# One attention step more between the scores and what is made of them: exp, transposes and value products moved in the queues of a hybrid encoder block

## The chip, the cores and the metric

The kernel runs on the 8 cores of one Trainium2 chip, one copy of the same program on each, and no core talks to another. A core has TensorE (PE: matmuls and transposes, into PSUM), VectorE (DVE), ScalarE (ACT), GpSimd (POOL) and SyncE (SP, which here only starts DMAs). Each engine works through its own queue of instructions in the order in which they were written, and waits at the head of that queue for semaphores that the others count up. The metric is the device time of the slowest core in microseconds. The kernel before took 1398.33 us, the median of 3 runs (1398.2 to 1398.8).

## The reference

The input is x of 2 sequences by 4096 tokens by 2048 channels, through one block:

```python
h = rms_norm(x, attn_norm_w)
q, k, v, gate_b, gate_c, u = split(h @ w_in)      # 1024, 256, 256, 1024, 1024, 1024 columns
attn = banded_attention(q, k, v, sinks)           # 8 query heads, 2 key heads of 128, |t-s| <= 128,
                                                  # distance penalty, a sink logit in the softmax
conv = gate_b * dwconv3(gate_c * u)               # three taps along the tokens
x = x + concat(rms_norm(attn), rms_norm(conv)) @ w_out
h = rms_norm(x, ffn_norm_w)
x = x + (silu(dwconv3(h @ w_gate)) * (h @ w_up)) @ w_down
return rms_norm(x, final_norm_w)
```

In the attention, each block of 128 queries meets three blocks of 128 keys. Its scores get a penalty by distance, the softmax runs over those 384 scores and one sink, and the probabilities multiply the values.

## The kernel before

Each core takes 1024 tokens of one sequence and a halo of 129 on either side. Everything is held transposed, channels along the partitions. The program has these stages: x comes in and keys and values are projected for all 1282 tokens; then a loop of `NSEG` = 96 steps, which is the stage of this change; the output projection (`out_mm`, L608); 44 chunks of the feed-forward part (gate L672, up L692, down L712 and, for the last group, L751); the final norm.

**The loop of 96 steps.** At step x TensorE computes one segment of the input projection (`seg`, L553: 16 matmuls into one of four PSUM banks, 342 or 343 columns wide). Three segments make one block of 128 output channels: blocks 0 to 7 are the query heads, and from block 8 (step 24) on, u, gate_c and gate_b of one conv group follow each other, so that a conv group takes 9 steps. The same loop carries the attention, which starts at step `AO` = 8 and takes one of `NATT` = 66 units (a head and a block of 128 queries, or, twice, the two last query columns of four heads) per step. A unit n goes through:

1. TensorE: `scores(n)` (L572), into bank 4 or 5 by turns.
2. VectorE: `score_min(n)`: adds the penalty (L1027) into one of two buffers `sb`; at edges of the band also the mask (L1033) and a copy of the sink (L1025); then the minimum (L1035).
3. ScalarE: `exp_scores(n)` (L817), from `sb` into one of two buffers `pf`, with the sum.
4. VectorE: `reciprocal(n)` (L1043).
5. GpSimd: `probabilities(n)` (L442), `pf` times the reciprocal, into one of three buffers `pn`.
6. TensorE: `turn(n)` (L581), three transposes into bank 6.
7. ScalarE: `turned_out(n)` (L826), bank 6 into one of two buffers `pt`.
8. TensorE: `mix_values(n)` (L596), three matmuls into bank 7.
9. ScalarE: `values_out(n)` (L840 and L842), bank 7 scaled and squared.

In which step each piece stands is written into every engine's loop. With s the step of `scores(n)`, before the change: the minimum and the exp stand in step s, the reciprocal and the probabilities in step s+1, the transposes and the copy `turned_out` in step s+3, the value products and `values_out` in step s+4. Bank 6 and bank 7 exist once: `turn(n)` waits for `turned_out(n-1)` (semaphore `ptc`), `mix_values(n)` for `values_out(n-1)` (`ave`). `score_min(n)` waits for the exp of unit n-2 (`s_exp`), as `sb` has two buffers, and `exp_scores(n)` for `probabilities(n-2)` (`pn`), as `pf` has two. `seg(x)` waits until the segment of step x-4 has left its bank (`seg_ev`).

**The conv work in the same queues.** I call the place in a conv group its phase, (x-24) mod 9. VectorE takes each segment out of its bank with one instruction (`seg_out`: L993, L1001, L1005 or L1009) in the step after it was computed. In phase 6 ScalarE computes the middle tap (`middle_tap`, L848) and VectorE after it the first tap (L1058); in phase 7 VectorE does the last tap (L1063) in place of `seg_out`, in phase 8 the scaling by the row's norm (L1068), then the two segments left over, and in the next step the third (the three L1009). ScalarE squares and scales the three thirds of the result (`conv_out`, L854 and L855): two in phase 0, after that step's exp, one in phase 1.

GpSimd also starts the loads of the weights (L405, L413), in every third step ahead of that step's `probabilities`.

Of the kernel before, what the change touches and what calls it, by code (L numbers as in the profile page):

```python
# [6 lines left out]
BF16 = mybir.dt.bfloat16  # L7
# [45 lines left out]
R1SQ = YCV + 4104  # L53
PBUF = R2 + 16452
PN = PBUF + 3080
PT = PN + 2304
BIAS2 = PT + 1536
Q9 = BIAS2 + 1032
BIAST = Q9 + 32
# [32 lines left out]
NATT = 66  # L92
NL = 258
AO = 8
# [72 lines left out]
class Mem:  # L167


    def __init__(self, arena, ps):  # L170
        self.arena = arena
        self.ps = ps
        cv = self.view
# [28 lines left out]
        self.q9 = cv(Q9, [2, 8], BF16)  # L202
        self.pf = [cv(PBUF, [385], F32), cv(PBUF + 1540, [385], F32)]
        self.sb = [cv(SBUF, [385], F32), cv(SBUF + 1540, [385], F32)]
        self.pn = [cv(PN + 768 * i, [384], BF16) for i in range(3)]
        self.pt = [cv(PT, [3, 128], BF16), cv(PT + 768, [3, 128], BF16)]
        self.biasT = cv(BIAST, [8, 384], BF16)
        self.kmask = cv(KMASK, [260], BF16)
# [187 lines left out]
def pool_program(e, dt, m, s):  # L396
# [40 lines left out]
    def probabilities(n):  # L437
        hq, i, nq, nk = att(n)
        e.wait_ge(s.rcp, n + 1)
        if n >= 3:  # L440
            e.wait_ge(s.t_mm, n - 2)
        e.tensor_scalar_mul(out=m.pn[n % 3][0:nq, 0:nk], in0=m.pf[n % 2][0:nq, 0:nk],  # L442
                            scalar1=m.st[0:nq, ST_RCP + n % 3:ST_RCP + n % 3 + 1]).then_inc(s.pn, 1)

    for i in range(4, 12):
# [4 lines left out]
    for x in range(3, NSEG + 1):  # L450
        if x % 3 == 0:
            i = 11 + x // 3
            if i < 36:
                load_win(i)
            else:
                load_wo(i - 36)
        if 0 <= x - AO - 1 < NATT:
            probabilities(x - AO - 1)
    for dc in range(8, 16):
        load_wo(dc)  # L460
    for h in range(6):
# [37 lines left out]
def pe_program(e, m, s):  # L499
# [75 lines left out]
    def turn(n):  # L575
        hq, i, nq, nk = att(n)
        e.wait_ge(s.pn, n + 1)
        if n >= 1:
            e.wait_ge(s.ptc, n)
        for kb in range(3):  # L580
            ins = e.transpose(out=m.psb(6)[:, kb, 0:nq], in_=m.pn[n % 3][0:nq, 128 * kb:128 * kb + 128],  # L581
                              identity=m.ident[0:nq, 0:nq])
        ins.then_inc(s.t_mm, 1)

# [31 lines left out]
    for x in range(NSEG):  # L616
        if 0 <= x - AO < NATT:
            scores(x - AO)
        if 0 <= x - AO - 3 < NATT:
            turn(x - AO - 3)  # L620
        if 0 <= x - AO - 4 < NATT:
            mix_values(x - AO - 4)
        if x == NATT + AO + 5:
            e.wait_ge(s.ave, 2 * NATT)
            for k in range(3):
                column_sums(0, k, 4 + k)
        if x == 1:
            x_sums()
        seg(x)
# [16 lines left out]
    for kc in range(8, 16):  # L646
        e.wait_ge(s.mixn, kc + 1)
        for dc in range(2):
            for k in range(3):
                ins = out_mm(dc, kc, k)  # L650
# [124 lines left out]
def act_program(e, m, s):  # L775
# [92 lines left out]
    for x in range(NSEG + 1):  # L868
        if x == AO - 2:
            v_scaled()  # L870
        if 0 <= x - AO - 3 < NATT:
            turned_out(x - AO - 3)
        if 0 <= x - AO - 4 < NATT:
            values_out(x - AO - 4)
        if 0 <= x - AO < NATT:
            exp_scores(x - AO)
        if x == NATT + AO + 6:
            e.wait_ge(s.st_mm, 3)
            e.activation(out=m.rstdbc[:, 0, :].rearrange("p (a b) -> p a b", a=3, b=SEG), in_=m.thirds(4, 0, SEG), func=AF.Ln,
                         scale=1.0 / 1024, bias=m.epsT).then_inc(s.st_ln, 1)  # L880
            e.wait_ge(s.st_ln, 1)
            e.activation(out=m.rstdbc[:, 0, :], in_=m.rstdbc[:, 0, :], func=AF.Exp, scale=-0.5).then_inc(s.st_ln, 1)
        if x > 24 and (x - 24) % 9 == 0:
            conv_out((x - 24) // 9 - 1, 0)
            conv_out((x - 24) // 9 - 1, 1)
        if x > 25 and (x - 24) % 9 == 1 or x == NSEG:
            conv_out((x - 24) // 9 - 1, 2)
        if x >= 24 and (x - 24) % 9 == 6:
            middle_tap((x - 24) // 9)
    for k, bk in enumerate((7, 3, 2)):  # L890
        e.wait_ge(s.st_mm, 3 + k + 1)
        e.activation(out=m.rstdbc[:, 1, SEG * k:SEG * (k + 1)], in_=ps[:, bk * 512:bk * 512 + SEG], func=AF.Ln,
# [69 lines left out]
def dve_program(e, m, s):  # L962
# [126 lines left out]
    for x in range(NSEG + 1):  # L1089
        ph = (x - 24) % 9  # L1090
        conv = x >= 24
        if x >= 1 and not (conv and ph >= 7):
            seg_out(x - 1)
        if x == 4:
            for g in range(2):
                e.tensor_tensor(out=m.kT[:, g, 0:EXT], in0=m.kraw[:, g, :], in1=m.r1bc[:, 0:EXT], op=ALU.mult).then_inc(s.kn, 1)
        if x in (12, 24):
            g = x // 12 - 1
            e.wait_ge(s.seg_ev, x)
            e.tensor_copy(out=m.q9[:, g, :].rearrange("p (a b) -> p a b", a=4, b=2), in_=m.qT[:, 4 * g:4 * g + 4, 1024:1026]).then_inc(s.q9, 1)  # L1100
        if x == 5:
            token_scales()
        if 0 <= x - AO < NATT:
            score_min(x - AO)
        if 0 <= x - AO - 1 < NATT:
            reciprocal(x - AO - 1)
        if conv and x < NSEG and ph == 6:
            first_tap((x - 24) // 9)
        if conv and ph == 7:
            last_tap((x - 24) // 9)  # L1110
        if conv and ph == 8:
            row_scale((x - 24) // 9)
            seg_out(x - 2)
            seg_out(x - 1)
        c = x - (NATT + AO + 7)
        if 0 <= c < 8:
            if c == 0:
                e.wait_ge(s.st_ln, 2)
                e.wait_ge(s.ave, 2 * NATT)
            norm_mix(0, c)  # L1120
# [181 lines left out]
```

## Time and profile before

| | |
|---|---|
| median of 3 runs | 1398.33 us (1398.2 to 1398.8) |
| the profiled execution, its own time | 1396.92 us |
| its span, slowest core (4) | 1395.9 us (the other cores 1394.3 to 1395.3) |
| TensorE busy in the span | 1353.0 us, 97% |
| VectorE, ScalarE, GpSimd busy | 644.4, 354.4, 207.5 us (46%, 25%, 15%) |
| share of the chain that ended last | PE 88%, DVE 4%, issue 3%, DMA 2%, ACT 2% |
| TensorE's granted clock, mean of core 4 | 0.995 |

The span runs from a core's first to its last instruction; the execution's own time is a microsecond longer. Busy time is the sum over an engine's instructions. The idle time that a row of the trace shows in brackets stands ahead of the row's instruction on its own engine, with the one that ended it behind the arrow.

### The profile page before, as it was taken

What the parts mean: (1) busy time and instruction counts of PE and PEld (TensorE: products, weight loads), DVE (VectorE), ACT (ScalarE), POOL (GpSimd) and SP (SyncE); (2) the same over time, 40 slices, a digit from 0 to 9 for tenths busy, and PEclk for the clock granted to TensorE, in tenths of its full rate; (3) what the DMA queues carried; (4) which work ended last, traced back from release to release, by engine and by line L of the source; (5) the groups of instructions that cost most, each with busy time, mean ns of one, the idle gap of its engine ahead of it and who ended that gap; (6) DMA issues with size and microseconds to landing.
All of it is one profiled execution on the core that took longest, in us unless ns stands there. A gap on an engine that the chain in (4) does not pass through costs nothing.

```text
span 1395.9 us, 21823 instructions; the slowest of 8 cores (1394.3 to 1395.9 us)
## 1 busy us (share of the span) xinstructions
PE 1353.0 (97%) x8373; PEld 794.4 (57%) x8442; DVE 644.4 (46%) x984; ACT 354.4 (25%) x666; POOL 207.5 (15%) x262
## 2 busy tenths in 40 slices
PE   5999998999999999999999999999999999999997
PEld 3667666666666555554455554445555445555467
DVE  4566667645533444443234444224444323444446
ACT  4645655632233311110011111001111000111233
POOL 1125545510010000000000000000000000100142
PEclk9999999999999999999999999999999999999999
DMA  9793332334973744443445443427444333961005
GB/s 222 197 156 63 60 62 47 62 62 99 249 130 52 124 81 76 75 76 57 83 62 102 76 76 61 76 49 117 76 76 76 56 70 65 164 106 31 0 36 207
DMA packets 34645, 126.21 MB, mean 90 GB/s; under 512 B 3944, under 2 KB 4208, under 8 KB 32496
## 3 DMA queue, kind: packets, MB, share of 16 engines
q0 software_dynamic: 23504, 97.37, 42.3%
q1 hardware_dynamic: 11040, 27.45, 5.9%
q8 instruction: 69, 1.13, 0.3%
q14 instruction: 32, 0.26, 0.1%
HBM read 213.78 MB, written 8.39 MB: 159 GB/s over the span
## 4 chain that ended last, share of the span: by engine, by line
PE 88%; DVE 4%; issue 3%; DMA 2%; ACT 2%; SPq 0%; DVEq 0%; ACTq 0%
PE ps L672 22%; PE ps L692 21%; PE ps L712 16%; PE ps L553 12%; PE ps L608 8%; PE ps L751 5%; DMA arena<-xB 1%; DMA arena<-xA 1%; DVE arena L1027 1%; PE ps L529 1%; PE ps L518 1%; PE ps L596 1%; PE ps L581 1%; PE ps L602 0%; DVE arena L1068 0%
## 5 line engine op out<-in xcount | busy, mean ns | idle before, releaser
L672 PE MATMUL ps<-arena 128*128 128x342 bf16 x2112 | 317.2, 308 | 0.0
L692 PE MATMUL ps<-arena 128*128 128x512 bf16 x1364 | 303.8, 379 | 2.5 <-issue 0.2
L672 PEld LDWEIGHTS ps<-arena 128*128 128x128 bf16 x2112 | 205.9, 97 | 110.3
L553 PE MATMUL ps<-arena 128*128 128x342 bf16 (+1 forms) x1536 | 235.7, 308 | 0.1
L692 PEld LDWEIGHTS ps<-arena 128*128 128x128 bf16 x1408 | 137.3, 98 | 163.0 <-issue 0.5
L712 PE MATMUL ps<-arena 128*128 128x512 bf16 x1035 | 227.3, 379 | 1.1
L921 ACT ACTIVATE arena<-arena 128x1024 f32<-128x1024 f32 x44 | 54.6, 1242 | 605.6 <-DVE arena L1148 605.6
L553 PEld LDWEIGHTS ps<-arena 128*128 128x128 bf16 x1536 | 146.1, 97 | 69.0 <-issue 0.4
L712 PEld LDWEIGHTS ps<-arena 128*128 128x128 bf16 x1056 | 103.3, 98 | 124.6
L1171 DVE TENSOR_TENSOR arena<-ps,arena 128x512 f32<-128x512 f32 x96 | 66.5, 693 | 156.4 <-PE ps L712 151.3
L608 PE MATMUL ps<-arena 128*128 128x342 bf16 x768 | 113.9, 308 | 1.5 <-DVE arena L1130 1.0
L442 POOL TENSOR_SCALAR arena<-arena 128x384 bf16<-128x384 f32 (+1 forms) x66 | 89.4, 1354 | 92.8 <-DVE arena L1043 91.3
L1147 DVE TENSOR_TENSOR arena<-ps,arena 128x1 f32<-128x1 f32 x44 | 7.0, 158 | 203.4 <-PE ps L672 203.0
L608 PEld LDWEIGHTS ps<-arena 128*128 128x128 bf16 x768 | 74.3, 97 | 40.8 <-issue 3.5
L1151 DVE SCALAR_TENSOR_TENSOR arena<-arena 128x1024 f32<-128x1024 f32 x44 | 56.6, 1285 | 63.3 <-ACT arena L921 63.3
L1157 DVE TENSOR_TENSOR arena<-arena 128x1024 f32<-128x1024 f32 x44 | 53.9, 1226 | 56.4 <-ACT arena L924 56.4
L751 PE MATMUL ps<-arena 128*128 128x128 bf16 (+2 forms) x700 | 77.5, 272 | 0.6 <-DVE arena L1162 0.4
L924 ACT ACTIVATE arena<-arena 128x1024 f32<-128x1024 f32 x44 | 46.5, 1057 | 123.5 <-DVE arena L1154 123.5
L421 POOL DMA_DIRECT2D arena<-w_gate x44 | 23.3, 530 | 322.3 <-PE ps L672 314.8
L751 PEld LDWEIGHTS ps<-arena 128*128 128x128 bf16 x704 | 54.3, 98 | 24.4 <-issue 1.5
L421 POOL DMA_DIRECT2D arena<-w_up x44 | 23.3, 530 | 264.2 <-PE ps L692 264.2
L1154 DVE SCALAR_TENSOR_TENSOR arena<-arena 128x1024 f32<-128x1024 f32 x44 | 56.5, 1285 | 4.6
(109 smaller groups left out, 1005.5 us busy)
## 6 DMA issues: line engine op xcount, KB each, us to landing
arena<-w_gate POOLq DMA_DIRECT2D x44, 512.0 KB, 6.3
arena<-w_up POOLq DMA_DIRECT2D x44, 512.0 KB, 6.3
arena<-w_down POOLq DMA_DIRECT2D x16, 1408.0 KB, 12.6
arena<-w_in POOLq DMA_DIRECT2D x32, 512.0 KB, 6.3
arena<-xT SPq DMA_DIRECT2D x16, 513.0 KB, 17.8
arena<-w_out POOLq DMA_DIRECT2D x16, 512.0 KB, 6.5
arena<-xB SPq DMA_DIRECT2D x16, 321.0 KB, 17.4
arena<-xA SPq DMA_DIRECT2D x16, 320.0 KB, 15.9
```

The source lines that it names most:

```text
L442: e.tensor_scalar_mul(out=m.pn[n % 3][0:nq, 0:nk], in0=m.pf[n % 2][0:nq, 0:nk], scalar1=m.st[0:nq, ST_RCP + n % 3:ST_RCP + n % 3 + 1]).the ...
L553: ins = e.matmul(ps[:, bk * 512:bk * 512 + n], lhsT=m.wob[:, (b + 4) % 8, kc, :], rhs=m.h1T[:, kc, c0:c0 + n], start=(kc == 0), stop=(kc = ...
L608: return e.matmul(ps[:, bk * 512:bk * 512 + SEG], lhsT=m.wob[:, (36 + dc) % 8, kc, :], rhs=m.mixT[:, kc, k * SEG:(k + 1) * SEG], start=(kc ...
L672: ins = e.matmul(ps[:, (GATE_BANK + k) * 512:(GATE_BANK + k) * 512 + SEG], lhsT=m.gub[:, sl, kc, :], rhs=m.h2T[:, kc, SEG * k:SEG * (k + 1 ...
L692: ins = e.matmul(ps[:, off:off + w], lhsT=m.gub[:, sl, kc, :], rhs=m.h2T[:, kc, cc:cc + w], start=(kc == 0), stop=(kc == 15))
L712: ins = e.matmul(ps[:, bk * 512:(bk + 1) * 512], lhsT=m.wdb[k % 2][:, kc, f0:f0 + 128], rhs=m.actb[ab][:, kc, half * 512:(half + 1) * 512] ...
L751: ins = e.matmul(ps[:, bk * 512 + q * nt:bk * 512 + (q + 1) * nt], lhsT=m.wdb[b][:, kc, f0:f0 + 128], rhs=m.actb[ab][:, kc, t0:t0 + nt], s ...
L921: e.activation(out=m.abuf, in_=m.gbuf[:, 1:1025], func=AF.Identity, scale=par[:, P_FW1 + c:P_FW1 + c + 1], bias=par[:, P_FB + c:P_FB + c + ...
L1151: e.scalar_tensor_tensor(out=a, in0=g[:, 0:1024], scalar=par[:, P_FW0 + c:P_FW0 + c + 1], in1=a, op0=ALU.mult, op1=ALU.add).then_inc(s.f2, 1)
L1154: e.scalar_tensor_tensor(out=a, in0=g[:, 2:1026], scalar=par[:, P_FW2 + c:P_FW2 + c + 1], in1=a, op0=ALU.mult, op1=ALU.add).then_inc(s.f2, 1)
L1157: e.tensor_tensor(out=a, in0=a, in1=m.r2bc[:, 0:1024], op=ALU.mult).then_inc(s.f2, 1)
L1171: e.tensor_tensor(out=xr, in0=ps[:, bk * 512:(bk + 1) * 512], in1=xr, op=ALU.add).then_inc(s.dn_add, 1)
```

## The change

The exp of unit n moves from step s to step s+1 on ScalarE, and within the step it now stands behind the middle tap as well as behind the copies `turned_out` and `values_out`. The reciprocal moves to s+2 and stands ahead of that step's minimum instead of behind it. The probabilities move to s+2, the transposes and `turned_out` to s+4, the value products and `values_out` to s+5. `pn` has four buffers instead of three. What closes the attention (column sums, their logarithm, the scaling of `mixT`) moves by one step. No instruction is added or removed that computes something.

```diff
-        self.pn = [cv(PN + 768 * i, [384], BF16) for i in range(3)]
+        self.pn = [cv(PN + 768 * i, [384], BF16) for i in range(4)]
...
     def probabilities(n):
         hq, i, nq, nk = att(n)
         e.wait_ge(s.rcp, n + 1)
-        if n >= 3:
-            e.wait_ge(s.t_mm, n - 2)
-        e.tensor_scalar_mul(out=m.pn[n % 3][0:nq, 0:nk], in0=m.pf[n % 2][0:nq, 0:nk],
+        if n >= 4:
+            e.wait_ge(s.t_mm, n - 3)
+        e.tensor_scalar_mul(out=m.pn[n % 4][0:nq, 0:nk], in0=m.pf[n % 2][0:nq, 0:nk],
...
-        if 0 <= x - AO - 1 < NATT:
-            probabilities(x - AO - 1)
+        if 0 <= x - AO - 2 < NATT:
+            probabilities(x - AO - 2)
...
         if 0 <= x - AO < NATT:
             scores(x - AO)
-        if 0 <= x - AO - 3 < NATT:
-            turn(x - AO - 3)
         if 0 <= x - AO - 4 < NATT:
-            mix_values(x - AO - 4)
-        if x == NATT + AO + 5:
+            turn(x - AO - 4)
+        if 0 <= x - AO - 5 < NATT:
+            mix_values(x - AO - 5)
+        if x == NATT + AO + 6:
...
-        if 0 <= x - AO - 3 < NATT:
-            turned_out(x - AO - 3)
         if 0 <= x - AO - 4 < NATT:
-            values_out(x - AO - 4)
-        if 0 <= x - AO < NATT:
-            exp_scores(x - AO)
-        if x == NATT + AO + 6:
+            turned_out(x - AO - 4)
+        if 0 <= x - AO - 5 < NATT:
+            values_out(x - AO - 5)
+        if x >= 24 and (x - 24) % 9 == 6:
+            middle_tap((x - 24) // 9)
+        if 0 <= x - AO - 1 < NATT:
+            exp_scores(x - AO - 1)
+        if x == NATT + AO + 7:
...
-        if x >= 24 and (x - 24) % 9 == 6:
-            middle_tap((x - 24) // 9)
...
+        if 0 <= x - AO - 2 < NATT:
+            reciprocal(x - AO - 2)
         if 0 <= x - AO < NATT:
             score_min(x - AO)
-        if 0 <= x - AO - 1 < NATT:
-            reciprocal(x - AO - 1)
...
-        c = x - (NATT + AO + 7)
+        c = x - (NATT + AO + 8)
```

How this moves the queues is seen best at step 30, phase 6 of the first conv group. ScalarE's queue there before, from the end of the copies of step 30 to the exp of step 31 (L842 is the square of `values_out`, L817 the exp, L848 the middle tap, L826 `turned_out`, L840 the scaling of `values_out`):

```order
L842 ACTIVATE arena<-ps 128x128
L817 ACTIVATE arena<-arena 128x385
L848 ACTIVATE arena<-arena 128x1026
L826 ACTIVATE arena<-ps 128x384
L840 ACTIVATE arena<-ps,arena 128x128
L842 ACTIVATE arena<-ps 128x128
L817 ACTIVATE arena<-arena 128x385
```

The same stretch of ScalarE's queue after the change:

```order
L842 ACTIVATE arena<-ps 128x128
L848 ACTIVATE arena<-arena 128x1026
L817 ACTIVATE arena<-arena 128x385
L826 ACTIVATE arena<-ps 128x384
L840 ACTIVATE arena<-ps,arena 128x128
L842 ACTIVATE arena<-ps 128x128
L817 ACTIVATE arena<-arena 128x385
```

The middle tap has moved ahead of the exp, and each exp in the second listing is that of the unit before the one that stood there.

VectorE's queue in steps 30 and 31 before (L1005 takes out a segment, L1027 adds the penalty, L1033 the mask, L1035 is the minimum, L1043 the reciprocal, L1058 and L1063 are the first and the last tap):

```order
L1005 TENSOR_TENSOR arena<-ps,arena 128x343
L1027 TENSOR_TENSOR arena<-ps,arena 128x384
L1035 TENSOR_SCALAR arena<-arena 128x385
L1043 RECIPROCAL arena<-arena 128x1
L1058 SCALAR_TENSOR_TENSOR arena<-arena 128x1026
L1027 TENSOR_TENSOR arena<-ps,arena 128x384
L1033 TENSOR_TENSOR arena<-arena 128x127
L1035 TENSOR_SCALAR arena<-arena 128x385
L1043 RECIPROCAL arena<-arena 128x1
L1063 SCALAR_TENSOR_TENSOR arena<-arena 128x1026
```

The same two steps of VectorE's queue after the change:

```order
L1005 TENSOR_TENSOR arena<-ps,arena 128x343
L1043 RECIPROCAL arena<-arena 128x1
L1027 TENSOR_TENSOR arena<-ps,arena 128x384
L1035 TENSOR_SCALAR arena<-arena 128x385
L1058 SCALAR_TENSOR_TENSOR arena<-arena 128x1026
L1043 RECIPROCAL arena<-arena 128x1
L1027 TENSOR_TENSOR arena<-ps,arena 128x384
L1033 TENSOR_TENSOR arena<-arena 128x127
L1035 TENSOR_SCALAR arena<-arena 128x385
L1063 SCALAR_TENSOR_TENSOR arena<-arena 128x1026
```

The reciprocal has moved from behind the minimum (and so from right ahead of a tap) to ahead of the penalty, and it is that of the unit before the one it was.

## Rows read from the trace of the kernel before

**Rows 1.** Spans and granted clock of the cores, the slowest core.

```profile
core 4: 1395.9 us, clock 0.995
```

**Rows 2.** Waits of TensorE, whole span: who waited for whom, total us, times, longest.

```profile
PE ps L581 <- POOL arena L442: 5.6, 5, 1.5
PE ps L581 <- ACT arena L826: 5.0, 5, 1.5
```

**Rows 3.** Windows: stretch, its length, busy us and instructions by engine, clock, DMA.

```profile
144.00:284.00 140.00, 128.94 (x1017) 87.21 (x1016) 93.05 (x265) 86.00 (x260) 71.07 (x60) 1.00 0.34 57
284.00:345.00 61.00, 61.00 (x433) 40.83 (x430) 31.58 (x41) 17.29 (x38) 6.05 (x10) 1.00 0.39 69
```

**Rows 4.** Timeline, TensorE's L572 (start us, us, what): steps 30, 33 to 36, 38, 39, 73.

```profile
144.56 0.33 PE L572 MATMUL ps<-arena 128*128 128x384 bf16 x1
...
153.04 0.33 PE L572 MATMUL ps<-arena 128*128 128x384 bf16 x1
...
157.05 0.33 PE L572 MATMUL ps<-arena 128*128 128x384 bf16 x1
...
159.89 0.32 PE L572 MATMUL ps<-arena 128*128 128x384 bf16 x1
...
164.65 0.33 PE L572 MATMUL ps<-arena 128*128 128x384 bf16 x1
...
170.34 0.32 PE L572 MATMUL ps<-arena 128*128 128x384 bf16 x1
...
173.18 0.33 PE L572 MATMUL ps<-arena 128*128 128x384 bf16 x1
...
281.24 0.28 PE L572 MATMUL ps<-arena 128*8 128x258 bf16 x1
```

**Rows 5.** Timeline of steps 30 to 35, all engines, the chain around the taps.

```profile
146.11 0.56 DVE L1035 TENSOR_SCALAR_CACHE_REDUCE arena<-arena 128x385 f32<-128x385 f32 x1
...
146.82 0.62 ACT L817 ACTIVATE arena<-arena 128x385 f32<-128x385 f32 x1 [0.69 <-DVE arena L1035]
...
147.43 1.23 ACT L848 ACTIVATE arena<-arena 128x1026 f32<-128x1026 f32 x1
...
148.78 1.29 DVE L1058 SCALAR_TENSOR_TENSOR arena<-arena 128x1026 f32<-128x1026 f32 x1 [2.03 <-ACT arena L848]
...
151.61 1.27 DVE L1063 SCALAR_TENSOR_TENSOR arena<-arena 128x1026 f32<-128x1026 f32 x1
...
151.92 2.07 POOL L442 TENSOR_SCALAR arena<-arena 128x384 bf16<-128x384 f32 x1 [3.70 <-DVE arena L1043]
...
153.51 0.30 DVE L1033 TENSOR_TENSOR arena<-arena 128x129 f32<-128x129 f32 x1
...
154.25 0.33 PE L581 MATMUL ps<-arena 128*128 128x128 bf16 x3 [0.88 <-POOL arena L442]
...
154.49 1.21 DVE L1068 TENSOR_TENSOR arena<-arena 128x1026 f32<-128x1026 f32 x1
...
155.80 1.36 DVE L1009 TENSOR_TENSOR arena<-ps,arena 128x342 f32<-128x342 f32 x3
...
158.79 0.62 ACT L817 ACTIVATE arena<-arena 128x385 f32<-128x385 f32 x1 [2.63 <-DVE arena L1035]
...
161.10 0.47 ACT L826 ACTIVATE arena<-ps 128x384 bf16<-128x384 bf16 x1
...
161.72 0.33 PE L581 MATMUL ps<-arena 128*128 128x128 bf16 x3 [1.50 <-ACT arena L826]
```

**Rows 6.** Timeline of step 38, one without conv work.

```profile
170.98 0.49 ACT L826 ACTIVATE arena<-ps 128x384 bf16<-128x384 bf16 x1 [0.62 <-PE ps L581]
171.04 0.55 DVE L1027 TENSOR_TENSOR arena<-ps,arena 128x384 f32<-128x384 f32 x1
...
171.71 0.56 DVE L1035 TENSOR_SCALAR_CACHE_REDUCE arena<-arena 128x385 f32<-128x385 f32 x1
...
172.57 1.24 POOL L442 TENSOR_SCALAR arena<-arena 128x384 bf16<-128x384 f32 x1 [1.53 <-DVE arena L1043]
```

More of the change, by code:

```diff
@@ L55 @@
 PN = PBUF + 3080
-PT = PN + 2304
+PT = PN + 3072
 BIAS2 = PT + 1536
@@ L580, in turn @@
         for kb in range(3):
-            ins = e.transpose(out=m.psb(6)[:, kb, 0:nq], in_=m.pn[n % 3][0:nq, 128 * kb:128 * kb + 128],
+            ins = e.transpose(out=m.psb(6)[:, kb, 0:nq], in_=m.pn[n % 4][0:nq, 128 * kb:128 * kb + 128],
                               identity=m.ident[0:nq, 0:nq])
```

## The prediction, made before the changed kernel ran

> **What bounds the kernel now.** I read the span and TensorE's share first. The slowest core has a span of 1395.9 us [rows 1], and the page gives TensorE 97% of it, so only time that TensorE stands still, or work taken off it, can move the result. The change takes no work off it. Second, the list of TensorE's waits, because it says what the change could remove at most. In the loop of 96 steps two kinds stand out, both ahead of the transposes L581: five waits for GpSimd's probabilities, 5.6 us, and five for ScalarE's copy out of bank 6, 5.0 us [rows 2]. Third, the windows: from 144 to 284 us TensorE is busy for 128.94 of 140.00 us, and right behind, from 284 to 345 us, for 61.00 of 61.00 [rows 3]. The holes are in the stretch where attention and conv groups share the loop, and nowhere after it.
>
> The idle times understate the loss, since a stop also costs the start of the weight loads and of the pipeline. I take the loss from the distance between the scores matmuls, one per step. A step without a stop takes 173.18 - 170.34 = 2.84 us. In the first group the steps 33 and 35 take 157.05 - 153.04 = 4.01 and 164.65 - 159.89 = 4.76, which is 1.17 and 1.92 too much. From step 30 to step 73 it is 281.24 - 144.56 = 136.68 us over 43 distances, against 43 x 2.84 = 122.12: **14.56 us too much** [rows 4], in five groups, some 2.9 each.
>
> Fourth, the timeline of one group, for the cause [rows 5]. In step 30 (start 144.56) the minimum starts at 146.11, the exp waits for it until 146.82, the middle tap stands behind the exp and starts at 147.43, and VectorE, idle for 2.03 us, begins the first tap at 148.78. That puts VectorE 4.22 us behind the start of its step with the two taps and the row scaling still to come. Two things follow. The probabilities that start at 151.92 come late, take 2.07 instead of 1.24 us [rows 5, 6], end at 153.99, and the transposes of step 33 wait for them until 154.25. And the exp of step 33 waits 2.63 us for its minimum, until 158.79; four conv copies stand behind it, so `turned_out` comes at 161.10 and the transposes of step 35 at 161.72, 1.50 us late.
>
> **The change, part by part, in one group.** I count from the start of step 30; steps start at 0, 2.84, 5.68, 8.52, 11.36, 14.20, 17.04 if nothing stops TensorE.
>
> A quiet step gives the offsets, against its start at 170.34 [rows 4, 6]: `turned_out` +0.64, penalty +0.70, minimum +1.37 to about +1.93, probabilities +2.23 to +3.47. The two parts of `values_out` follow `turned_out`; ScalarE is free at about +1.56 (the end of L842, from 0.49, 0.36 and 0.28 us that overlap by a tenth each).
>
> *Middle tap.* It needs only VectorE's `seg_out` of that step, done at about +0.8. It starts at 1.56 instead of 2.87 (147.43 - 144.56), ends at 2.79, and the first tap starts 0.12 later as it does now, at 2.91 instead of 4.22 (148.78 - 144.56). Gain 1.3 us of VectorE's delay.
>
> *Exp one step later.* The exp of unit n now finds its minimum long done. ScalarE is no longer stopped by VectorE, so in step 33 (start 8.52) the exp of the unit before runs at about 10.1, where now it starts at 158.79 - 144.56 = 14.23. The exp and the four conv copies take 161.10 - 158.79 = 2.31 us [rows 5], so `turned_out` of step 34 comes at about 12.4 plus the wait for the second `seg_out`, at most 12.5, and ends by 13.0. The transposes of step 35 want it at 14.36. **The five waits for ScalarE go, with 1.4 us to spare.** Next in its queue is the exp of step 34, at about 13.3; it needs a minimum that VectorE ends at about 13.2 (below), then the last conv copies end near 15.0, and `turned_out` of step 35 ends at 15.5 against 17.2 wanted.
>
> *VectorE's queue.* First tap 2.91 to 4.20; reciprocal; penalty, mask and minimum with 0.67 between penalty and what follows it [rows 6] and 0.42 for the mask: to 5.9; last tap to 7.2; reciprocal at 7.2; sink, penalty, mask, minimum to 9.0; row scaling to 10.2 (today 154.49 + 1.21 - 144.56 = 11.14); the three L1009, 1.36 us together, from 10.3: the first is out at about 10.7, and `seg` of step 34 wants its bank at 11.9. Slack 1.2 us.
>
> *Probabilities and transposes.* The unit whose reciprocal stands at 7.2 gets its probabilities from 7.4 to 8.7 and is transposed at 11.5, in step 34. The next reciprocal stands behind the three L1009, at 11.6; probabilities 11.8 to 13.1; wanted at 14.4 in step 35. Slack 1.3 us. The one after: 13.6, probabilities to 15.0, wanted at 17.2. **The five waits for GpSimd go.** The fourth `pn` buffer keeps this free: the probabilities of a unit need the transposes of four units before, in the same step as three units before in the old order, so nothing new is waited for.
>
> *New waits.* Penalty(n+2) and the reciprocal ahead of it wait for exp(n), which stands only one step before. In a quiet step it ends at 1.56 + 0.81 = 2.37 (the exp and its sum), and the penalty wants it at 2.84 + 0.70 = 3.54: slack 1.17. Queued behind the reciprocal is all of VectorE, the bank evacuations of `seg` among it. Cost: nothing up to that slack, and beyond it the difference, in every step (the last rival prices it).
>
> *The weight loads* on GpSimd's queue come out every third step as before; the probabilities behind them are now later in their own step's life but start earlier within the step (+1.1 instead of +2.2), and a load's issue of 0.58 us ahead of them shifts that to about +1.4, inside the slack. *SP's queue* waits for the last segment and moves with it. *The ends* of the attention only shift: the transposes start with step 12 instead of 11 and end with 77 instead of 76, column sums and the norm scaling one step later in a stretch where TensorE has no gap [rows 3], with 13 steps left to the end of the loop. Price 0.
>
> **Sum.** All of 14.56 us, less the three steps with the small last units, whose narrow weight loads cost about 0.1 each and stay, gives 14.3; the fast steps of 2.82 and 2.83 give back as much. I take **-14.5 us**. Nothing after the loop depends on absolute time but transfers, and TensorE is full there, so the gain arrives at the end. The profiled execution's own 1396.92 us becomes 1382.4. The median lies 1.41 us above that execution, so the median forecast is 1398.33 - 14.5 = **1383.8 us**. Bounds: 0 at the least if the same waits return, 14.9 at the most (43 steps at 2.83).
>
> **A rule weighed.** The trace shows probabilities that start at 151.92, 0.31 us into the last tap, taking 2.07 instead of 1.24 us; 152.88, the tap's end, plus some 1.1 is their end [rows 5, 6]. But a mask addition of two SBUF inputs that starts at 153.51, while those probabilities still run, takes 0.30 us, and it is not held up [rows 5]. The Trainium skill (SBUF — State Buffer, "Who interferes with whom") says that a VectorE instruction with two SBUF inputs and a GpSimd instruction that reads SBUF exclude each other for a whole instruction, whichever starts first. The first row agrees, the second doesn't for a short instruction; what it would do is the first rival.
>
> **The rivals.**
>
> *GpSimd first, VectorE held (chance 0.09).* Now the reciprocal stands right ahead of a tap, so the tap wins and GpSimd waits. After the change the reciprocal stands ahead of the penalty, and the probabilities run just before the mask, the last tap and the row scaling. If these were each held until the probabilities end, VectorE would lose 0.6 at the mask of step 31 (4.9 to 5.5), 0 to 0.3 at the last tap, and 0.6 at the mask of step 32: 1.2 to 1.5, against slacks of 1.2 and 1.3. That gives 0.1 to 0.5 us per group, 2.5 in all: 1386. With a hold of a full 1.24 at each of three instructions it is 3.7 less 1.2, 2.5 per group, 12.5 in all: 1396.
>
> *ScalarE's half stays (0.07).* If the exp in step 33 or 34 is still held by a late minimum, or the conv copies by late segments, only the waits for GpSimd go: 14.5 split as 5.6 to 5.0 [rows 2] makes 7.7, so 1390.6. Against it stands that 4.1 us of ScalarE's delay in step 33 would have to come back.
>
> *The change doesn't do it (0.04).* The gain in the loop is eaten by a transfer in the output projection or feed-forward that TensorE then meets 14 us earlier: 1398. Every load is started by a semaphore that moves too, and DMA is at 0.34 and 0.39 in the windows [rows 3], so little speaks for it.
>
> *Slower (0.04): the exp becomes the clock of the loop.* Place: the reciprocal and the penalty of step s+2 behind the exp of step s+1, in all 64 steps that have one. It decides from 1.17 us of lateness of the exp on; each 0.1 us beyond costs 6.4 us. To be slower by 3 us it must eat the 14.5 as well: 17.5/64 = 0.27 beyond, an exp 1.44 us later than in the quiet step, time 1401. No row shows such a delay on ScalarE, whose instructions of a step sum to under 2 of 2.84 us.
>
> **How the numbers follow.** Full gain: 0.76, own range 1383.0 to 1385.5. I want 8 in 10: below, 1382.6 (14.9 of gain and the runs' spread of 0.5 downward); above, 1389.0, which takes in the lower part of the first rival and a remnant of a wait of about 1 us in each group. That leaves out ScalarE's half, the dear end of the first rival, the transfer and the slower case, 0.18 together. What a measurement of this kernel tells from no change is 0.2%, 2.8 us. Faster: 0.76 + 0.07 + nearly all of 0.09, 0.91; same 0.05; slower 0.04.
>
> **What would show it.** In the profile after: no wait of L581 for L442 or L826 above 0.3 us; distances of L572 of 2.82 to 2.95 throughout; the first tap about 2.9 us behind the start of its step; exp waiting for the minimum no more; the probabilities near the taps at 1.24 us. Wrong would be any TensorE wait for `seg_ev` (L553 behind L1009 or L1001), VectorE's L1043 waiting for L817 in most steps, or TensorE busy below 139 of the 140 us from step 30 on.

## The result, and the profile after

| | before | after |
|---|---|---|
| median of 5 runs each, taken together | 1398.28 us | 1384.32 us |
| ratio | | 0.990 (95%: 0.9888 to 0.9912) |
| span of the slowest core | 1395.9 us (core 4) | 1384.9 us (core 3) |
| step 30 to step 73 of the loop | 136.68 us | 122.43 us |
| probabilities (L442), mean of 66 | 1354 ns | 1234 ns |

Faster by 13.96 us; 1383.8 had been forecast. In some executions of several of these kernels, before and after among them, the cores of a die run at a lower granted clock and take longer (one of the five after took 1443.53 us); the medians here take in such executions, the ratios and single times leave them out. The loop gave 136.68 - 122.43 = 14.25 us on core 4, and 14.26 and 14.27 on cores 3 and 0. The spans of two cores compare less well, because the start of the loop moves with the loading of the first weights: step 8 begins at 83.48 us on core 4 before and at 86.83 us on core 3 after. On core 4 in both it is 1395.9 and 1380.7.

First TensorE's waits after, all of at least 0.7 us (who waited for whom; us in total, times, longest):

```profile
PE ps L518 <- DMA arena<-w_kv: 19.0, 5, 10.1
PE ps L723 <- POOL arena L491: 1.7, 1, 1.7
PE ps L518 <- ACT arena L787: 1.2, 1, 1.2
PE ps L608 <- DVE arena L1130: 1.0, 1, 1.0
PE ps L728 <- ACT arena L949: 0.7, 1, 0.7
```

The two lines of [rows 2] are gone; what is left stands before the loop (L518) or behind it. The window that answers to the first of [rows 3]:

```profile
144.00:284.00 140.00, 140.00 (x1134) 97.58 (x1132) 102.26 (x280) 90.91 (x279) 67.29 (x64) 1.00 0.36 62
```

TensorE is busy for all of the 140.00 us, where it was for 128.94. The same step 30 and the five behind it, after, from the timeline (start us, us, engine, what); it answers to [rows 4, 5]:

```profile
147.57 0.33 PE L572 MATMUL ps<-arena 128*128 128x384 bf16 x1
...
149.01 1.25 ACT L848 ACTIVATE arena<-arena 128x1026 f32<-128x1026 f32 x1
...
150.14 0.62 ACT L817 ACTIVATE arena<-arena 128x385 f32<-128x385 f32 x1
...
150.38 1.29 DVE L1058 SCALAR_TENSOR_TENSOR arena<-arena 128x1026 f32<-128x1026 f32 x1 [0.60 <-ACT arena L848]
...
151.96 1.24 POOL L442 TENSOR_SCALAR arena<-arena 128x384 bf16<-128x384 f32 x1 [1.82 <-DVE arena L1043]
...
152.30 0.39 DVE L1033 TENSOR_TENSOR arena<-arena 128x127 f32<-128x127 f32 x1
...
153.29 1.28 DVE L1063 SCALAR_TENSOR_TENSOR arena<-arena 128x1026 f32<-128x1026 f32 x1
...
154.87 1.24 POOL L442 TENSOR_SCALAR arena<-arena 128x384 bf16<-128x384 f32 x1 [1.67 <-DVE arena L1043]
...
156.20 1.22 DVE L1068 TENSOR_TENSOR arena<-arena 128x1026 f32<-128x1026 f32 x1
...
157.53 1.36 DVE L1009 TENSOR_TENSOR arena<-ps,arena 128x342 f32<-128x342 f32 x3
...
159.20 1.23 POOL L442 TENSOR_SCALAR arena<-arena 128x384 bf16<-128x384 f32 x1 [1.87 <-DVE arena L1043]
...
159.85 0.47 ACT L826 ACTIVATE arena<-ps 128x384 bf16<-128x384 bf16 x1
```

Read it against the start of step 30: the first tap begins 2.81 us in (4.22 before), the probabilities at 7.30 end at 8.54, those at 11.63 end at 12.86, and `turned_out` of step 34 begins at 12.28. Both probabilities are in time for their transposes, at 11.5 (step 34) and 14.3 (step 35), and so is that copy, for the transposes at 14.3 that overwrite bank 6. No distance between two L572 of steps 30 to 73 is above 2.94.

### The profile page after: what moved, and what is told of

Its sections match the earlier page's. It is cut to its first block, busy times and chain, and to the rows that moved or that the text cites. A ratio compares the mean times of both kernels' runs of the same rounds, so it can differ in the third digit from the quotient of the medians.

```text
span 1384.9 us, 21891 instructions; the slowest of 8 cores (1380.2 to 1384.9 us)
## 1 busy us (share of the span) xinstructions
PE 1353.5 (98%) x8442; PEld 794.8 (57%) x8442; DVE 646.4 (47%) x984; ACT 350.9 (25%) x666; POOL 200.1 (14%) x262
## 4 chain that ended last, share of the span: by engine, by line
PE 95%; DMA 2%; DVE 1%; ACT 1%; SPq 0%; issue 0%; ACTq 0%; DVEq 0%; POOLq 0%
PE ps L672 22%; PE ps L692 22%; PE ps L712 16%; PE ps L553 16%; PE ps L608 8%; PE ps L751 5%; DMA arena<-xA 2%; PE ps L529 1%; PE ps L596 1%; PE ps L581 1%; PE ps L518 1%; PE ps L572 1%; DMA arena<-w_kv 1%; PE ps L602 1%; SPq L376 0%
## 5 line engine op out<-in xcount | busy, mean ns | idle before, releaser
L692 PE MATMUL ps<-arena 128*128 128x512 bf16 x1408 | 313.3, 379 | 0.0
L712 PE MATMUL ps<-arena 128*128 128x512 bf16 x1056 | 228.4, 379 | 0.0
L608 PE MATMUL ps<-arena 128*128 128x342 bf16 x768 | 113.9, 308 | 1.5 <-DVE arena L1130 1.0
L608 PEld LDWEIGHTS ps<-arena 128*128 128x128 bf16 x768 | 74.3, 97 | 40.8 <-issue 3.4
L442 POOL TENSOR_SCALAR arena<-arena 128x384 bf16<-128x384 f32 (+1 forms) x66 | 81.4, 1234 | 69.4 <-DVE arena L1043 68.7
```

The lines of the kernel that those rows point to most:

```text
L442: e.tensor_scalar_mul(out=m.pn[n % 4][0:nq, 0:nk], in0=m.pf[n % 2][0:nq, 0:nk], scalar1=m.st[0:nq, ST_RCP + n % 3:ST_RCP + n % 3 + 1]).the ...
L608: return e.matmul(ps[:, bk * 512:bk * 512 + SEG], lhsT=m.wob[:, (36 + dc) % 8, kc, :], rhs=m.mixT[:, kc, k * SEG:(k + 1) * SEG], start=(kc ...
L692: ins = e.matmul(ps[:, off:off + w], lhsT=m.gub[:, sl, kc, :], rhs=m.h2T[:, kc, cc:cc + w], start=(kc == 0), stop=(kc == 15))
L712: ins = e.matmul(ps[:, bk * 512:(bk + 1) * 512], lhsT=m.wdb[k % 2][:, kc, f0:f0 + 128], rhs=m.actb[ab][:, kc, half * 512:(half + 1) * 512] ...
```

## The experiments

I used the loop from the start of step 30 to the start of step 73 as the finest measure (`loop` below). It stands in the trace and doesn't contain the start of the kernel. Ratios are against the kernel before on the same chip in the same session.

### The middle tap ahead of the exp, and nothing else

```diff
+        if x >= 24 and (x - 24) % 9 == 6:
+            middle_tap((x - 24) // 9)
         if 0 <= x - AO < NATT:
             exp_scores(x - AO)
...
-        if x >= 24 and (x - 24) % 9 == 6:
-            middle_tap((x - 24) // 9)
```

> Kernel before with one edit: on ScalarE the middle tap stands ahead of the exp of the same step. Lateness theory (each group of steps 30 to 35 loses what its two late pieces miss their step by): the first tap starts 2.9 us into its step instead of 4.2; the wait for the probabilities shrinks from about 1.1 to 0 to 0.3 us per group, but the exp of step 33 still waits for its minimum (13.6 instead of 14.2 us after the start of step 30) with four conv copies behind it, so the transposes of step 35 come 2.1 us late against 1.5 before. Distance loss per group 2.9 to about 2.2, gain 4 us in all: 1394. Rival, the tap's place is what mattered: 1385 or less. Rival, it does not matter: 1398.

Measured: 1390.29 against 1397.21 us, ratio 0.9964 (0.9932 to 0.9997; the interval is wide for one execution of 1408.53 us beside seven of 1388.9 to 1390.82), loop 129.15 on core 2 (129.13 to 129.25 on six cores, 129.64 and 129.67 on the other two). The waits for the probabilities are gone and those for `turned_out` are 4.1 us in five. The waits are the ones expected, but the gain is 7.5 us in the loop instead of 4, and the time lies between the 1394 expected and the rival's 1385. The term that was wrong can be read in the run with the tap and the transposes below, which has the same chain.

### Transposes and value products one step later, and nothing else

```diff
-        if 0 <= x - AO - 3 < NATT:
-            turn(x - AO - 3)
         if 0 <= x - AO - 4 < NATT:
-            mix_values(x - AO - 4)
+            turn(x - AO - 4)
+        if 0 <= x - AO - 5 < NATT:
+            mix_values(x - AO - 5)
```

and the same for `turned_out` and `values_out`, with four `pn` buffers; what closes the attention moves along by a step.

> Kernel before with the transposes, value products and their copies one step later and four pn buffers; exp, reciprocal, probabilities and middle tap as before. Lateness theory: the five waits for the probabilities (5.6 us) go to 0, but the exp of step 33 is as late as before and the transposes of step 35, now not delayed by a first stop, wait 2.8 us for the copy out of bank 6 instead of 1.5. Gain only 1 to 2 us: 1397. Rival, the two kinds of waits are separate: the first kind's share goes and the other stays, gain 7 to 8 us: 1390.6.

Measured: 1402.44 and 1403.05 us, **slower than before**, against an expected 1397. The waits for GpSimd did go, and those for ScalarE grew, as the lateness theory says, but to 11.1 us in six. So far the rival (two separate kinds of waits) is out. But the loop takes 140.0 to 143.3 us on the eight cores (141.74 on core 1), where an expected gain of 1 to 2 us would have made it some 135: some 5 us and more had no term in my sum. I repeated it.

> The same kernel as in the run with only the transposes and value products one step later, for its time against the kernel before. Its first trace shows one stop of about 2.6 us per group in place of two shorter ones, and in the second, third and fourth group TensorE's granted clock at half for some 3 us behind that stop. If that is its doing each time, the loop from step 30 to step 73 takes 140 to 142 us again (136.7 before) and the time is 1400 to 1403, slower than before. If the first run was a mishap of that execution: 136 to 137 us and 1397.

Measured: 1403.18 against 1397.39, ratio 1.0045 (1.0028 to 1.0062), loop 141.49 on core 2, 140.03 to 142.92 over the cores. The timeline of TensorE on core 2 in the second group, from step 44 to the start of step 45:

```profile
188.26 0.32 PE L572 MATMUL ps<-arena 128*128 128x384 bf16 x1
191.15 0.21 PE L581 MATMUL ps<-arena 8*128 8x8 bf16 x3 [2.56 <-ACT arena L826]
191.56 0.48 PE L596 MATMUL ps<-arena 128*128 128x128 bf16 x3 [0.20 <-ACT arena L842]
191.84 3.91 PE L553 MATMUL ps<-arena 128*128 128x343 bf16 x16
195.59 0.33 PE L572 MATMUL ps<-arena 128*128 128x384 bf16 x1
```

Before, TensorE stopped twice in each group, 0.6 to 1.5 us each [rows 2, 5]. Here it stops once, for 2.56 us, and the 16 matmuls behind the stop take 3.91 us instead of 2.5. The windows of the same run say why (the third number from the end is the granted clock):

```profile
188.00:191.00 3.00, 0.58 (x4) 0.16 (x2) 2.75 (x11) 2.78 (x8) 2.22 (x2) 1.00 0.97 157
191.00:194.00 3.00, 2.65 (x14) 1.59 (x15) 0.52 (x3) 2.95 (x12) 1.50 (x2) 0.55 0.11 23
194.00:197.00 3.00, 3.00 (x23) 1.94 (x21) 1.02 (x3) 0.77 (x4) 0.58 (x1) 0.88 0.00 0
```

In the first execution the middle of that stretch, cut finer, reads 0.50 throughout: TensorE was granted 1.2 GHz of 2.4. The first group on this core has a stop of the same length and keeps its clock (1.00); on core 3 of the same execution the same stop, in the same place, is followed by the slow matmuls. First core 2, then core 3:

```profile
162.22 0.33 PE L581 MATMUL ps<-arena 128*128 128x128 bf16 x3 [2.55 <-ACT arena L826]
162.81 2.51 PE L553 MATMUL ps<-arena 128*128 128x343 bf16 x16
...
159.55 0.48 PE L581 MATMUL ps<-arena 128*128 128x128 bf16 x3 [2.54 <-ACT arena L826]
160.23 3.77 PE L553 MATMUL ps<-arena 128*128 128x343 bf16 x16
```

So neither the length of the stop nor its place decides alone. The stops of the five groups are 2.55, 2.56, 2.1, 1.9 and 1.75 us long. In the two executions of this kernel, 16 cores in all, slow matmuls (the 16 in 3.72 to 4.18 us, not in 2.51) follow them on 10, 16, 14, 8 and 2 cores. The Trainium skill (TensorE: Matmul & The Clock Gate, "HAM oscillation — how this bites in real kernels") describes waits that recur in a loop and send the engine back to half clock, so that the work behind them starts slow; the trace agrees in this, 3.91 us against 2.5 behind a stop of 2.56.

### The same, with the stop filled by matmuls nobody needs

```diff
+        if x > 33 and (x - 24) % 9 == 2 and x - AO < NATT:
+            e.wait_ge(s.seg_ev, x - 3)
+            for _ in range(12):
+                e.matmul(ps[:, (x % 4) * 512:(x % 4) * 512 + SEG], lhsT=m.wob[:, (x // 3 + 4) % 8, 0, :],
+                         rhs=m.h1T[:, 0, 128:128 + SEG], start=True, stop=True)
         if 0 <= x - AO - 4 < NATT:
             turn(x - AO - 4)
```

> The same kernel with twelve more matmuls (342 columns, 1.9 us, their result is overwritten) into the bank of the step's own segment ahead of the transposes of the step in which TensorE stands still for 2.6 us (phase 2 of each conv group). Clock theory: the granted clock stays at full, the distances of 7.0 to 7.5 and 6.9 us in the later groups become at most 5.9, the loop from step 30 to 73 takes 136 to 137 us instead of 140 to 142, and the time falls by 3 to 5 us although TensorE does 60 matmuls more. Rival, the long distances have another cause (waits, a transfer): the loop takes as long as without them or up to 2 us longer.

Measured: 1396.9 us, ratio to before 0.9995 (0.9985 to 1.0005), loop 136.68. The same place in its timeline and window:

```profile
187.59 1.90 PE L622 MATMUL ps<-arena 128*128 128x342 bf16 x12
190.32 0.21 PE L581 MATMUL ps<-arena 8*128 8x8 bf16 x3 [0.83 <-ACT arena L831]
190.73 0.33 PE L596 MATMUL ps<-arena 128*128 128x128 bf16 x3 [0.20 <-ACT arena L847]
190.91 2.51 PE L553 MATMUL ps<-arena 128*128 128x343 bf16 x16
```

```profile
190.50:194.40 3.90, 3.70 (x32) 2.63 (x31) 1.07 (x5) 3.13 (x12) 1.68 (x2) 1.00 0.01 2
```

Sixty matmuls more, and the kernel is 6 us faster than without them: the clock stays at 1.00 and the 16 matmuls take 2.51. The long distances fall from 7.33, 7.00 and 6.59 to 5.82, 5.34 and 5.11. With the clock held, the one long stop costs what the two shorter ones cost before (136.67 to 136.69 on all eight cores, against 136.66 to 136.73). So postponing the transposes alone moves a stop, removes none, and pays for the longer one with the clock.

### The exp one step later, without the tap's new place

```diff
-        if x >= 24 and (x - 24) % 9 == 6:
-            middle_tap((x - 24) // 9)
         if 0 <= x - AO - 1 < NATT:
             exp_scores(x - AO - 1)
...
+        if x >= 24 and (x - 24) % 9 == 6:
+            middle_tap((x - 24) // 9)
```

> Changed kernel with one edit undone: the middle tap stands at the end of ScalarE's step again, behind the exp (which is now that of the unit before, so it waits for nothing). Lateness theory: the first tap starts about 3.5 us into its step instead of 2.8, every later piece of the group 0.6 later, which is inside all slacks (the smallest 1.2): no wait of the transposes, 1384.3, gain 14 as the whole change. Rival, the tap's place carries part of the gain: 1387 to 1391.

Measured: 1382.87 against 1397.21, ratio 0.9903 (0.9887 to 0.9918), loop 122.42, no wait of TensorE in the loop. The first tap begins 3.4 us into its step, 0.6 later than in the changed kernel, and nothing comes of it:

```profile
145.62 1.25 ACT L848 ACTIVATE arena<-arena 128x1026 f32<-128x1026 f32 x1
146.98 1.29 DVE L1058 SCALAR_TENSOR_TENSOR arena<-arena 128x1026 f32<-128x1026 f32 x1 [1.19 <-ACT arena L848]
```

With the exp off VectorE's back, the tap's place is worth nothing. The rival is out.

### The tap and the later transposes, without the later exp

> Changed kernel without the later exp: middle tap ahead of the exp, transposes four and value products five steps behind, four pn buffers, but exp, reciprocal and probabilities in their old steps and places. Lateness theory: no wait for the probabilities, but the exp of step 33 still stops ScalarE with four conv copies behind it, the transposes of step 35 about 2.1 us late in each group: 10 us lost, gain 4: 1394. Rival, more steps of distance are what gives the gain wherever they are: 1385.

This is the changed kernel with `exp_scores(x - AO)`, `reciprocal(x - AO - 1)` behind the minimum and `probabilities(x - AO - 1)` as before. Measured: 1389.88 against 1397.21, ratio 0.995 (0.9934 to 0.9966), loop 129.19 (core 2), so the same as with the tap alone (129.15). More distance alone gives nothing, and the rival is out. The wait that stays, from the first group (step 30 starts at 145.48):

```profile
158.30 0.62 ACT L817 ACTIVATE arena<-arena 128x385 f32<-128x385 f32 x1 [2.63 <-DVE arena L1035]
...
160.62 0.47 ACT L826 ACTIVATE arena<-ps 128x384 bf16<-128x384 bf16 x1
```

The exp comes at 158.30 - 145.48 = 12.82 us, where I had 13.6 and where it was 14.23 before [rows 5]. The difference to before is 1.41, just what the first tap gained (4.22 to 2.81). I had carried only 0.6 of it through VectorE's queue. That explains the 4 us expected and the 7.5 measured, here and with the tap alone.

### The transposes back, with the rest of the change in place

```diff
-        if 0 <= x - AO - 4 < NATT:
-            turn(x - AO - 4)
-        if 0 <= x - AO - 5 < NATT:
-            mix_values(x - AO - 5)
+        if 0 <= x - AO - 3 < NATT:
+            turn(x - AO - 3)
+        if 0 <= x - AO - 4 < NATT:
+            mix_values(x - AO - 4)
```

> Changed kernel with transposes and value products back at three and four steps behind the scores; exp, reciprocal and probabilities stay one step later, the middle tap first. Lateness theory, from the changed kernel's rows: probabilities of a quiet step end 0.6 us before the transposes would want them, those behind the three bank evacuations of phase 8 and 0 end 12.9 us after the start of step 30 and are wanted at 11.5: one wait for GpSimd of 1.4 us in each group, none for ScalarE. Loss 7 to 8 us, time 1391 to 1392. Rival, the later exp alone does it: 1384.3.

Measured: 1389.91 against 1398.66, ratio 0.9943 (0.9923 to 0.9963), loop 128.93. One wait per group, for GpSimd:

```profile
156.86 1.23 POOL L442 TENSOR_SCALAR arena<-arena 128x384 bf16<-128x384 f32 x1 [1.73 <-DVE arena L1043]
158.32 0.18 PEld L581 LDWEIGHTS ps<-arena 128*128 128x128 bf16 x3 [1.52 <-issue]
158.35 0.33 PE L581 MATMUL ps<-arena 128*128 128x128 bf16 x3 [1.18 <-POOL arena L442]
```

Those are the probabilities whose reciprocal stands behind the three bank evacuations L1009, 11.6 us after the start of step 30 (145.23), as worked out. The loss is 6.5 us against 7 to 8 expected. The rival (the later exp alone does it) is out.

### How near the exp is to becoming the clock

Every exp is computed twice, and in a second kernel three times.

```diff
+        for r in range(1):
+            e.activation(out=m.pf[n % 2][0:nq, 0:nk + 1], in_=m.sb[n % 2][0:nq, 0:nk + 1], func=AF.Exp, scale=-1.0,
+                         bias=st[0:nq, ST_MIN + n % 3:ST_MIN + n % 3 + 1]).then_inc(s.pad, 1)
+            e.wait_ge(s.pad, 1 * n + r + 1)
```

> Changed kernel with every exp computed twice, one after the other (the extra one without its sum; the result is the same). It adds about 0.8 us per step to ScalarE ahead of the exp that counts. If the slack of a quiet step is what the prediction said (1.17 us between the end of the exp and the penalty that waits for it), the loop keeps its 2.84 us in quiet steps; ScalarE then has some 25 of 25.6 us of work in a conv group, so a group loses 0 to 1 us: 1384 to 1390. Rival (the exp sets the clock of the loop almost at once): 0.3 us or more per step, 64 steps, 1404 or more.

Measured: 1383.6 us, ratio 0.9897 (0.9875 to 0.992), loop 122.42. The extra exp delays the one that counts by 0.72 us, and TensorE doesn't notice.

> Changed kernel with every exp computed three times: about 1.6 us more per step. The exp then ends 0.4 us behind the moment at which the penalty wants it, and ScalarE has about 3.2 us of work per step of 2.84 and 32 in a conv group of 25.6: the loop should go at ScalarE's pace, about 0.4 us more per quiet step and 7 per group, some 40 us in all: about 1425. It shows what the slower rival would have looked like. If the exp is not on the way at all: 1384.

Measured: 1398.45 us in its one run, loop 137.68, against some 1425 expected. My estimate of ScalarE's load was too high. In a quiet step with two extra exps, `turned_out` starts at 139.39 and again at 142.20 and 145.02, and ScalarE waits for no other engine between them, so its step takes 2.81 us, and the quiet steps keep their pace: from step 8 to step 30 it is 60.74 us, as in the changed kernel. Only the conv groups lose, 15 us in all, with thirteen waits of TensorE for ScalarE:

```profile
PE ps L582 <- ACT arena L831: 8.5, 13, 1.2
```

```profile
DVE arena L1048 <- ACT arena L822: 34.6, 28, 2.7
```

The second row is VectorE's own list in the same kernel, from 144 to 284 us: its reciprocal waits for the exp 28 times, 34.6 us in total. That is the wait that the prediction feared, but it isn't shown to be what costs the time. TensorE waits for the copy out of bank 6, and ScalarE is full: from `turned_out` of step 30 to that of step 39, one whole conv group, it goes from instruction to instruction and never waits for another engine.

```profile
145.02 0.48 ACT L831 ACTIVATE arena<-ps 128x384 bf16<-128x384 bf16 x1
...
174.02 0.47 ACT L831 ACTIVATE arena<-ps 128x384 bf16<-128x384 bf16 x1
```

These 29.00 us stand against nine steps of 2.84, 25.6 us. That is 3.4 too much per group, and over the five groups TensorE loses 15.25 us. The price of what the change gave is thus reached between 0.72 and 1.42 us of extra ScalarE work per step, and by ScalarE's sum over a conv group.

### GpSimd's probabilities done twice

```diff
+        e.tensor_scalar_mul(out=m.pn[n % 4][0:nq, 0:nk], in0=m.pf[n % 2][0:nq, 0:nk],
+                            scalar1=m.st[0:nq, ST_RCP + n % 3:ST_RCP + n % 3 + 1]).then_inc(s.pad, 1)
+        e.wait_ge(s.pad, n + 1)
```

> Changed kernel with every probabilities instruction on GpSimd done twice (same result). GpSimd is then at work for about 2.6 of 2.84 us in a step, so the taps and the mask of VectorE must start while one of them runs. If whichever starts first holds the other out for a whole instruction, the last tap and the row scaling take up to 1.2 us longer or one of GpSimd's two instructions does, and VectorE's mask addition up to 0.9 longer; a conv group loses 1 to 3 us, 1389 to 1399. If a VectorE instruction that starts second is not held (as the mask addition beside the probabilities in the kernel before, 0.30 us), the taps stay at 1.2 to 1.3 us and GpSimd alone is slowed: 1384 to 1388.

Measured: 1388.51 us in its one run, just above the 1384 to 1388 for the case that only GpSimd is slowed; loop 128.2 on core 2 and 125.5 on the other seven. The two orders side by side, on core 2, first GpSimd ahead of VectorE's tap, twice, then the tap ahead of GpSimd:

```profile
148.59 1.24 POOL L443 TENSOR_SCALAR arena<-arena 128x384 bf16<-128x384 f32 x1
...
149.03 1.28 DVE L1067 SCALAR_TENSOR_TENSOR arena<-arena 128x1026 f32<-128x1026 f32 x1
...
151.41 1.24 POOL L443 TENSOR_SCALAR arena<-arena 128x384 bf16<-128x384 f32 x1
...
151.91 1.22 DVE L1072 TENSOR_TENSOR arena<-arena 128x1026 f32<-128x1026 f32 x1
...
253.05 1.28 DVE L1067 SCALAR_TENSOR_TENSOR arena<-arena 128x1026 f32<-128x1026 f32 x1
253.11 2.34 POOL L446 TENSOR_SCALAR arena<-arena 128x384 bf16<-128x384 f32 x1 [0.17 <-POOL arena L443]
```

A tap that starts 0.44 or 0.50 us into a GpSimd instruction takes its usual 1.28 or 1.22 us, and GpSimd's takes its 1.24. A GpSimd instruction that starts 0.06 us into a tap takes 2.34. Taps that start sooner behind GpSimd are held a little: at 0.04, 0.09 and 0.22 us they take 1.63, 1.58 and 1.44. Once, with the row scaling at 0.04, it was GpSimd that was held (2.29 us). VectorE held for a whole instruction, the dear end of the rival, doesn't occur in this run.

## Why the prediction came out as it did

**The bound and the size of the hole.** Right. TensorE's stops in the loop were 14.56 us in distances, and 14.25 of them went. The sum took 14.5, "as much" being given back by the fast steps; that was 0.25 too much, and 14.3, the figure before that allowance, was the better one. The three slow steps around the small last units stayed (2.92, 2.88 and 2.94), as said. Two more, steps 44 and 45 of 2.94 and 2.92, weren't counted: before, they were step 43, of 2.93, and a part of the stop of step 44. Two bounds of the prediction don't follow from its numbers: 43 steps at 2.83 allow a gain of 15.0 us, not 14.9, and 14.9 with 0.5 of spread ends at 1382.9, not 1382.6. Neither changes the forecast.

**The middle tap.** Start of the first tap at 2.91 forecast, 2.81 measured. Last tap 5.9 and 5.72, row scaling 9.0 and 8.63, first evacuation of a bank 10.3 and 9.96. I was a little late at each place, because I let an instruction start where the one before it ends; in the trace both engines start it some 0.1 us sooner (the middle tap at 1.44 instead of 1.56, the reciprocal behind the first tap at 4.01, the tap's own end being 4.10). But the run without the tap's new place shows that this edit carries nothing in this combination. The prediction listed it first and gave it a gain of 1.3 us of VectorE's delay, which is nearly what was measured (1.41) and was not needed.

**The exp one step later.** Right in mechanism and size: `turned_out` of step 34 at 12.4 forecast, 12.28 measured; the exp of step 34 at 13.3 and 13.05. This edit removes the waits for ScalarE, and no other does: with it absent they are 4.1 us (tap alone), 4.8 us (tap and transposes) and 11.1 us (transposes alone). The edit takes the reciprocal's new place and the later probabilities with it; these parts were not separated, and the later exp was never run alone, with neither of the other two edits beside it.

**The transposes one step later.** Right for the units behind L1009: probabilities to 13.1 forecast, 12.86 measured; with the transposes back there is the wait of 1.18 us that this gives. What the prediction doesn't say is that this edit taken alone makes the kernel slower. The three edits don't add. In loop times:

| | loop, us |
|---|---|
| before | 136.68 |
| tap | 129.15 |
| transposes | 140.0 to 143.3 |
| transposes, stop filled | 136.68 |
| tap, transposes | 129.2 |
| tap, exp | 128.93 |
| exp, transposes | 122.42 |
| all three | 122.43 |

The later transposes are worth 6.5 us beside the later exp, nothing beside the tap, and -3.3 to -6.7 alone, all of it by the clock, since with the stop filled it is 0.

**The cost of new waits.** The prediction set the slack of a quiet step at 1.17 us and a price of 6.4 us for each 0.1 beyond. The slack holds at 0.72 more (no cost), but the price was wrong: at 1.42 more, 0.25 beyond the slack, the 22 steps from 8 to 30 still lose nothing, though the reciprocal waits for the exp 13 times there, 4.4 us in all. The likely reason, not tested by itself, is that a late reciprocal holds VectorE first, and TensorE only once VectorE's idle time in the step is used up. By the prediction's price 0.25 us would have cost 16 us over 64 steps, and 15.25 were measured; that they agree is chance, as all of it was lost in the conv groups, where ScalarE's own sum went over TensorE's.

**The first rival.** Its mechanism exists for the first part of GpSimd's instruction only, and its size of 0.6 us at each mask was too big. The masks that start during probabilities:

| starts after GpSimd's start by | takes, us | alone |
|---|---|---|
| 0.08 to 0.09 | 0.65 to 0.66 | 0.29 |
| 0.15 | 0.59 | 0.29 |
| 0.33 to 0.34 | 0.39 | 0.29 |
| 0.39 to 0.40 | 0.33 | 0.29 |
| 0.46 to 0.49 | 0.29 | 0.29 |

(masks of 127 to 129 columns in the changed kernel; 15 of them.) VectorE is held until about 0.45 us behind the start of GpSimd's instruction, and no longer, though that instruction goes on to 1.24. That is 0.4 us at most, inside every slack. The row of [rows 5] that spoke against a whole hold (a mask of 0.30 us beside running probabilities) was the right one to trust over the rule of the Trainium skill (SBUF — State Buffer, "Who interferes with whom"), which makes the second of the two wait until the first is done: the runs agree with it when VectorE starts first (2.34 us), and not when GpSimd does.

**The others.** ScalarE's half did not stay, and the time didn't go elsewhere. The parts behind the loop show the same waits as before (L608 for L1130 1.0, L723 1.7, L728 0.7).

## What to carry to other kernels

Where one engine must never wait, take for every instruction in the queues that feed it the moment it is wanted and the moment it is ready, and look for the in-order queue in which a ready instruction stands behind one that waits. Here it was a copy out of a PSUM bank behind an exp that waited for VectorE, and letting the exp lag by a step took it away. More distance between producer and consumer helps only for what is late by itself; what is stuck behind another's wait comes just as late, and two short stops may join into a long one.

## What the runs showed that I had not expected

- A single stop of TensorE per group, of 1.75 to 2.57 us, can cost more than its length: behind 50 of 80 such stops (16 cores, five groups) the next 16 matmuls took 3.72 to 4.18 us instead of 2.51, in the second group on core 2 3.91 us with a granted clock of half. Before it fell there the engine had done nothing for 2.56 us, and then three small transposes and three matmuls. Twelve superfluous matmuls in the stop took this away: 1403.18 to 1396.9 us. A stop of 1.94 us was followed by the same in the run with doubled probabilities (16 matmuls in 4.16 us), and stops of up to 1.51 us in the kernel before were not. The same stop of 2.55 us in the first group was followed by it on some cores and not on others; what decides between them stays open.
- GpSimd's tensor-scalar holds a VectorE instruction with two SBUF inputs only for the first 0.4 to 0.45 us of its 1.24 us, while VectorE's tap holds GpSimd to its own end (2.07 us [rows 5], 2.34 us).
- ScalarE took on 1.42 us more per step, up to 2.81 of 2.84 us, and TensorE lost nothing in quiet steps. In the conv groups the same load came to 29.0 us for nine steps of 25.6, and there it cost 15 us.
